# Buffers of attention moved, so that expert weights of pairs 1 and 2 load during it; one down matrix more held ahead

## The diff under test

Attention's data is arranged anew so that parts of W1, NORM and R are free earlier. A new buffer EX of 3,072 columns holds the probabilities, then the raw rows of the router, then a down matrix; the scratch for DMA descriptors is set to 4,096 bytes. `OUT_ORDER` changes the order of the output projections, since half 0 of `w_out` now lies in TMP and is loaded later. The pool masks are built at the start of the kernel, and the pool weights are loaded and scaled during layer 0's experts.

```diff
+        EX = sb("extra", 3072)
+        xs0 = R[:, 4096:8192].rearrange("p (b d) -> p b d", b=NB)
-        kv = W1[:, 8192:11264].rearrange("p (b c) -> p b c", b=NB)
+        kv4 = W1[:, 8192:11264].rearrange("p (k c) -> p k c", k=4)
+        kv2 = W1[:, 8192:11264].rearrange("p (k c) -> p k c", k=2)
-        wout = [W1[:, 4096 * h:4096 * h + 4096].rearrange("p (k n) -> p k n", k=KD) for h in range(2)]
+        wout = [w.rearrange("p (k n) -> p k n", k=KD) for w in (TMP[:, 0:4096], W1[:, 4096:8192])]
-        prob = R[:, 0:2048].rearrange("p (u h n) -> p u h n", u=2, h=2)
+        prob = EX[:, 0:2048].rearrange("p (u h n) -> p u h n", u=2, h=2)
-        rx = [x.rearrange("p (k t) -> p k t", k=KD) for x in xg]
+        rx = [EX[:, 1024 * s:1024 * s + 1024].rearrange("p (k t) -> p k t", k=KD) for s in range(2)]
+        dn_early = EX[:, 0:2048]
+        OUT_ORDER = [(0, 1), (1, 1), (0, 0), (1, 0), (2, 0), (2, 1), (3, 1), (3, 0)]
+        def early(l, i):
+            return (l, i) in ((0, 3), (1, 4))
+            def load_down_early(l, i):
+                e = l * NE + 2 * i
+                sp.dma_start(dn_early, wd_rows[e:e + 1].rearrange("a p f -> p (a f)")).then_inc(s_dnx, 16)
...
             load_wout(1)
+            sp.wait_ge(s_mt, 8)
+            load_down(0, 1, (0,))
+            sp.wait_ge(s_mean, 4)
+            load_down(0, 2)
+            sp.wait_ge(s_c4, 2)
+            load_gate_up(0, 2, 0, (1,))
             sp.wait_ge(s_pj, 20)
+            load_gate_up(0, 1, 0)
+            sp.wait_ge(s_yt, 4)
             load_wout(0)
             for l in range(LAYERS):
                 n = 1 + 2 * l
                 if l == 0:
                     sp.wait_ge(s_ob, NB)
-                    sp.dma_start(w_pool ...)
-                    sp.dma_start(pool_b, ...)
-                    sp.dma_start(pool_sc, ...)
-                    load_down(0, 1)
-                    load_down(0, 2)
+                    load_gate_up(0, 2, 0, (0,))
+                    load_down(0, 1, (1,))
                 for b in range(NB):
                     sp.wait_ge(s_xs[b], n)
-                    sp.dma_start(norm_dram[b * P:(b + 1) * P, :], xs[:, b, :]).then_inc(s_st, 16)
+                    sp.dma_start(norm_dram[b * P:(b + 1) * P, :], (xs if l else xs0)[:, b, :]).then_inc(s_st, 16)
                     if l == 0 and b == 0:
                         sp.wait_ge(s_op, 2 * NB - 1)
-                        load_gate_up(0, 1, 0)
-                if l == 0:
-                    sp.wait_ge(s_op, 2 * NB)
-                    load_gate_up(0, 1, 1)
+                        load_gate_up(0, 1, 1)
+                    if l == 0 and b == 2:
+                        sp.wait_ge(s_op, 2 * NB)
+                        load_gate_up(0, 2, 1)
...
                 sp.wait_ge(s_st, 16 * NB * (l + 1))
                 sp.wait_ge(s_lg, NB * (l + 1))
-                load_gate_up(l, 2, 0)
                 if l == 0:
+                    load_down_early(0, 3)
+                    sp.dma_start(w_pool ...)
+                    sp.dma_start(pool_b, ...)
+                    sp.dma_start(pool_sc, ...)
                     load_router(sp, 1)
-                load_gate_up(l, 2, 1)
+                else:
+                    load_gate_up(1, 2, 0)
+                    load_gate_up(1, 2, 1)
+                    load_down_early(1, 4)
...
# GpSimd, in experts(l)
+                    if l == 0 and 5 <= i <= 7:
+                        scale_pool_weights(i - 5)
...
# ScalarE, ahead of the first gate_rows_out
+            act.wait_ge(s_zst, 16)
...
# TensorE: the down product reads its first matrix from dn_early in the two early pairs
-                    down(dw, 0)
-                    down(dw, 1).then_inc(s_y, 1)
+                    down(dw, 0, first)
+                    down(dw, 1, first).then_inc(s_y, 1)
...
-    nc = _bacc.Bacc("TRN2", target_bir_lowering=False, num_devices=1)
+    nc = _bacc.Bacc("TRN2", target_bir_lowering=False, num_devices=1, dynamic_dma_scratch_size=4096)
```

More of the change, by code:

```diff
@@ L173, in build @@
         w_pool = R[:, 4096:6144].rearrange("p (c e) -> p c e", c=8)
-        band = R[:, 6144:6656].rearrange("p (g t) -> p g t", g=4)
-        band0 = R[:, 6656:7168].rearrange("p (g t) -> p g t", g=4)
+        band = EX[:, 2048:2560].rearrange("p (g t) -> p g t", g=4)
+        band0 = EX[:, 2560:3072].rearrange("p (g t) -> p g t", g=4)
         spill = spill_t[:, :].rearrange("p (g t) -> p g t", g=4)
         pool_b = R[:, 7168:8192]
-        pool_sc = TMP[:, 4864:5888]
+        pool_sc = R[:, 6144:7168]
         far_diag = TMP[:, 0:P]
@@ L192, in build, with kv_at @@
         UNITS = [(br, b, i) for b in range(NB) for br in range(2) for i in range(4)]
+        OUT_ORDER = [(0, 1), (1, 1), (0, 0), (1, 0), (2, 0), (2, 1), (3, 1), (3, 0)]
+        def kv_at(kind, b):
+            if kind in ("kw", "vw"):
+                c = 512 + 768 * (b // 2) + P * (b % 2)
+                return kv2[:, 0 if kind == "kw" else 1, c:c + P]
+            return kv4[:, ("kc", "vc", "ks", "vs").index(kind), b * P:(b + 1) * P]
         def first_key(br, b):
@@ L363, in extra, with down_loads, down_count @@
             return l == 1 and i == 3
-        def down_fill(l, i):
-            return slot_fill(l, i) - (1 if l == 1 and i > 3 and i % 3 == 0 else 0)
+        def early(l, i):
+            return (l, i) in ((0, 3), (1, 4))
+        def down_loads(l, i):
+            return 0 if extra(l, i) else 1 if early(l, i) else 2
+        def down_count(l, i):
+            w = SLOTS[l][i % 3]
+            return 16 * sum(down_loads(l2, i2) for l2 in range(l + 1) for i2 in range(MAIN)
+                            if SLOTS[l2][i2 % 3] == w and (l2, i2) <= (l, i))
         def half(l, i, h):
@@ L385, in x_ready @@
         def x_ready(n, b):
-            return [(s_x[b], 16), (s_x1, 2 * (b + 1)), (s_cb, b + 1), (s_x3, b + 1)][n]
+            return [(s_x[b], 16), (s_x1, (3, 4, 6, 8)[b]), (s_cb, b + 1), (s_x3, b + 1)][n]
         rt, at = {}, [0]
@@ L444, in load_win, with load_gate_up @@
                 sp.dma_start(dst, src).then_inc(s_w[ch], 16)
-            def load_gate_up(l, i, h):
+            def load_gate_up(l, i, h, ms=(0, 1)):
                 s = SLOTS[l][i % 3]
@@ L452, in load_gate_up @@
                     for m, rows in enumerate((wg_rows, wu_rows)):
+                        if m not in ms:
+                            continue
                         sp.dma_start(gu[s][:, h, m, :], rows[e + h:e + h + 1].rearrange("a p f -> p (a f)"))\
@@ L458, in load_gate_up, with load_down @@
                       .then_inc(s_gul[h][s], 16)
-            def load_down(l, i):
+            def load_down(l, i, which=(0, 1)):
                 s = SLOTS[l][i % 3]
-                for a in range(2):
+                for a in which:
                     e = l * NE + 2 * i + a
+                    if early(l, i) and a == 0:
+                        continue
                     sp.dma_start(dn[s][:, a, :], wd_rows[e:e + 1].rearrange("a p f -> p (a f)"))\
                       .then_inc(s_dnl[s], 16)
+            def load_down_early(l, i):
+                e = l * NE + 2 * i
+                sp.dma_start(dn_early, wd_rows[e:e + 1].rearrange("a p f -> p (a f)")).then_inc(s_dnx, 16)
             def load_down_half(l, i, h):
@@ L556, in _ @@
                 sp.wait_ge(s_lg, NB * (l + 1))
-                load_gate_up(l, 2, 0)
                 if l == 0:
+                    load_down_early(0, 3)
+                    sp.dma_start(w_pool.rearrange("p (g i) e -> p g i e", g=4),
+                                 t["w_pool"][0].rearrange("g (p i) e -> p g i e", i=2)).then_inc(s_poolw, 16)
+                    sp.dma_start(pool_b, t["b_pool"].rearrange("o g e -> o (g e)").to_broadcast([P, D]))\
+                      .then_inc(s_poolw, 16)
+                    sp.dma_start(pool_sc, t["pool_scale"].to_broadcast([P, D])).then_inc(s_poolw, 16)
                     load_router(sp, 1)
-                load_gate_up(l, 2, 1)
+                else:
+                    load_gate_up(1, 2, 0)
+                    load_gate_up(1, 2, 1)
+                    load_down_early(1, 4)
                 for i in range(3, MAIN):
@@ L673, in _ @@
             pool.sem_inc(s_const, 1)
+            g.memset(band0[:, 3, 16:P], 1.0 / 16)
+            for k in range(16):
+                ins = g.memset(band0[:, 3, k:k + 1], 1.0 / (k + 1))
+            link(ins)
+            for i, w in enumerate((2, 4, 8, 16)):
+                g.memset(band[:, i, :], 1.0 / w)
+                ins = g.memset(spill[:, i, :], 1.0 / w)
+                if w < 16:
+                    g.memset(band0[:, i, w:P], 1.0 / w)
+                    g.tensor_copy(band0[:, i, 0:w], band0[:, 3, 0:w])
+            link(ins)
+            for i, w in enumerate((2, 4, 8, 16)):
+                for m in (band, band0):
+                    select(m[:, i, :], 0.0, 0, [[1, P]], -1)
+                    select(m[:, i, :], 0.0, w - 1, [[-1, P]], 1)
```

(124 more changed lines are left out.)

## The program it belongs to

```python
for layer in range(2):
    xn = rms_norm(x, mix_norm[layer])
    if layer == 0:
        au, av, q, kc, vc, ks, vs, kw, vw, gl = split(xn @ w_in)
        ya = chunked_spatial_gating(au, av, a_v_gain, a_w_s, a_b_s)
        yb = native_sparse_attention(q, kc, vc, ks, vs, kw, vw, gl, ...)
        x = x + concat([ya, yb]) @ w_out
    else:
        x = x + multiscale_pool(xn, w_pool, b_pool, pool_scale)
    xn = rms_norm(x, ffn_norm[layer])
    # router: softmax over 4 groups, best group, its 2 best of 8 experts
    for g in range(4):                                   # w_gate, w_up: 1024x256, w_down: 256x1024 per expert
        h = silu(einsum('bsd,edf->bsef', xn, w_gate[g])) * einsum('bsd,edf->bsef', xn, w_up[g])
        y = y + einsum('bsef,efd->bsd', h * combine[:, :, g, :, None], w_down[g])
    x = x + y
```

## Baseline

| | before |
|---|---|
| time, median of 3 runs | 851.76 us (849.83 to 851.76) |
| span of the profiled execution | 847.7 us |
| PE (TensorE matmul) busy | 772.4 us, 91% |
| DVE / ACT / POOL busy | 253.6 / 247.4 / 100.8 us |
| DMA queue q1 (weights and rows) | 241.16 MB, 72.6% of 16 engines |
| DMA queue q0 (gathers and scatters) | 15.83 MB, 5.0% |

### One profiled run, no edit

How to read it: one execution, slowest core, us unless ns; L and a number is a source line. 1 busy time by engine, 2 the same in 40 slices (tenths; PEclk the granted TensorE clock), 3 DMA queues, 4 the chain that set the end, 5 groups by cost and what they waited for, 6 DMA issues and landing times.

```text
span 847.7 us, 10208 instructions
## 1 busy us (share of the span) xinstructions
PE 772.4 (91%) x3913; PEld 369.3 (44%) x3913; DVE 253.6 (30%) x587; ACT 247.4 (29%) x590; POOL 100.8 (12%) x168
## 2 busy tenths in 40 slices
PE   7999999999999989999887879799899998797976
PEld 6544544545555553333332323289333333332322
DVE  1011527674554173111010101363811111111116
ACT  4321346473343532122111112275112112111112
POOL 3000000000000711211101100040011111101011
PEclk9999999999999999999998989999999999899999
DMA  7996220020000799999999999999799999999997
GB/s 265 245 319 255 100 64 36 24 77 1 1 1 1 301 399 370 417 419 419 420 423 419 419 415 415 389 424 390 309 384 418 420 419 419 422 417 423 414 406 281
DMA packets 75825, 257.65 MB, mean 304 GB/s; under 512 B 27885, under 2 KB 29421, under 8 KB 55808
## 3 DMA queue, kind: packets, MB, share of 16 engines
q1 hardware_dynamic: 67136, 241.16, 72.6%
q0 software_dynamic: 8640, 15.83, 5.0%
HBM read 246.39 MB, written 26.21 MB: 322 GB/s over the span
## 4 chain that ended last, share of the span: by engine, by line
PE 77%; DMA 8%; DVE 5%; issue 4%; ACT 3%; SPq 3%; DVEq 0%; POOLq 0%
PE ps L1990 24%; PE ps L1698 12%; PE ps L2004 11%; PE ps L1850 6%; PE ps L1984 3%; DMA w_pair<-in_w_exp_up_dram 3%; PE ps L1763 3%; DMA rest<-in_w_exp_down_dram 3%; PE ps L1906 2%; PE ps L1775 2%; PE ps L1918 2%; PE ps L1956 2%; PE ps L2130 2%; PE ps L1680 2%; SPq L457 1%
## 5 line engine op out<-in xcount | busy, mean ns | idle before, releaser
L1990 PE MATMUL ps<-w_pair,tmp 128*64 128x512 f32 x704 | 167.4, 630 | 30.9 <-issue 18.1
L1990 PEld LDWEIGHTS ps<-w_pair,tmp 128*64 128x64 f32 x704 | 54.1, 145 | 130.2 <-issue 115.8
L1698 PE MATMUL ps<-w_pair,norm 128*128 128x512 f32 (+1 forms) x256 | 99.0, 546 | 0.4 <-ACT norm L845 0.4
L1138 DVE TENSOR_TENSOR tmp<-tmp,ps 128x256 f32<-128x256 f32 x32 | 13.5, 421 | 267.5 <-ACT tmp L1015 267.5
L1015 ACT ACTIVATE tmp<-ps 128x256 f32<-128x256 f32 x32 | 12.3, 384 | 255.8 <-PE ps L1990 255.8
L2004 PE MATMUL ps<-w_pair,tmp 128*64 128x512 f32 x336 | 76.7, 598 | 2.8 <-ACT tmp L1018 2.0
L1990 PE MATMUL ps<-norm,tmp 128*64 128x512 f32 x320 | 71.1, 595 | 7.0 <-issue 3.4
L1698 PEld LDWEIGHTS ps<-w_pair,norm 128*128 128x128 f32 x256 | 48.5, 192 | 47.5 <-issue 44.6
L695 POOL DMA_INDIRECT expert_rows<-tmp x30 | 30.2, 1005 | 315.0 <-DVE tmp L1559 315.0
L1850 PE MATMUL ps<-w_pair,norm 128*128 128x512 f32 x128 | 58.0, 593 | 0.0
L1559 DVE COPY tmp<-ps 128x512 f32<-128x512 f32 x30 | 20.8, 692 | 91.7 <-PE ps L2004 91.7
(11 more groups left out here) (259 smaller groups left out, 850.1 us busy)
## 6 DMA issues: line engine op xcount, KB each, us to landing
w_pair<-in_w_exp_gate_dram SPq DMA_DIRECT2D x44, 1024.0 KB, 22.5
w_pair<-in_w_exp_up_dram SPq DMA_DIRECT2D x44, 1024.0 KB, 24.9
w_pair<-in_w_exp_down_dram SPq DMA_DIRECT2D x38, 1024.0 KB, 26.1
rest<-in_w_exp_down_dram SPq DMA_DIRECT2D x22, 1024.0 KB, 23.7
norm<-in_w_exp_gate_dram SPq DMA_DIRECT2D x20, 1024.0 KB, 23.5
norm<-in_w_exp_up_dram SPq DMA_DIRECT2D x20, 1024.0 KB, 24.1
w_pair<-in_w_in_dram SPq DMA_DIRECT2D x4, 2048.0 KB, 13.5
norm<-expert_rows SPq DMA_DIRECT2D x16, 512.0 KB, 8.0
```

Source lines behind the costliest of these rows:

```text
L1698: ins = mm(bank(4 + i % 4)[:, 0:n], xT[:, k, b * P:(b + 1) * P], w[:, k, :], start=(k == 0), stop=(k == KD - 1))
L1990: ins = mm(bank(2)[64 * a:64 * a + 64, :], xgT[:, k, 64 * a:64 * a + 64], gu[w][:, a, :, k * FE:(k + 1) * FE], start=(k == 0), stop=(k == ...
```

## Expected

It took TensorE to bound attention and, from pair 8, the DMA to bound the expert stages. Gains of 1 + 2.5 + 2.5 = 6 us, kept as 5.5, gave 846.3 us, range 842.5 to 850.0.

## Measured

The edit saved 0.79% of the run time.

The changed kernel took 844.68 us (median of 4 runs, 844.22 to 846.57) beside 850.84 us before: ratio 0.9921, interval 0.9906 to 0.9936. Timed again with the same code it took 846.76 us (median of 6 runs) against 851.52 us: ratio 0.9933, interval 0.9913 to 0.9954. The gain is 5 to 6 us. The ten runs of the changed kernel fall in two groups, five at 844.2 to 844.8 us and five at 846.6 to 846.9 us.

A forecast was written before the change was run, and what follows sets the result against it.

The forecast's parts named there:

- 2.5 us for each: Expert stages: one early down matrix per layer, 1.05 MB at 420 GB/s, takes 2.5 us off a full queue.
- most of the 6 MB moved into attention: Loads of pairs 1 and 2 moved into attention: about 6 MB, mostly claimed not worth its bytes.
- the queue had almost caught up: Before the change, around pair 0's first gate/up half: queue 0.82 busy at 233 GB/s, so little left to gain.
- what was still queued when pair 0 began: Start of layer 0's experts: loads still queued before the change, counted as a gain of 1 us.
- layer 0's matrix as 2.5 us on top: Layer 0's pair 3: one down matrix loaded ahead of the buffer gate, 2.5 us added to the 1 us.
- The 0.5 us that the prediction took off for small delays: New output projection order and weights scaled between gathers: small delays, cutting the gain from 6 to 5.5 us.
- 81 GB/s between 610 and 614 us: Layer 1: the DMA's low rate there was taken as room for pair 4's early down matrix, worth 2.5 us.
- The other side: Smaller descriptor scratch stops gathers and scatters overlapping: 18.2 us per pair, not 15 to 17; slower by over 0.3%: 0.10.
- The price of 890 us: Whole kernel, both layers together, at about 890 us if gathers and scatters could not be in flight together.

## Afterwards

### Why the prediction was right, and the step that was not

The prediction was 846.3 us with 842.5 to 850.0; measured were 844.7 and 846.8 us in the two timings.

**The main cause.** It is the new buffer, in which one down matrix of layer 0's pair 3 and one of layer 1's pair 4 are loaded before pair 0 of their layer has run; after that, each further load waits for a buffer, and the weight queue is soon full. With both matrices taken out and all else kept, the kernel took 851.7 us, the time of the kernel before (ratio 1.0003, interval 0.9991 to 1.0016). With the one of layer 1 alone it took 849.4 us (0.9969). From layer 0's first expert product to its last gate/up half it is 215.5 us with the matrix and 218.0 without; from layer 1's first expert product to its last down half 199.7 and 202.1. The prediction had 2.5 us for each, 1.05 MB at 420 GB/s; the traces give 2.5 and 2.4 us. Layer 0's matrix needs the moved loads for it, as told below. The Trainium skill, DMA: Bandwidth & Descriptors, section Bandwidth, lists 425 GB/s for a 16 MB transfer; this trace's 420 GB/s over the expert stages is close to it.

**What a byte loaded ahead is worth.** The prediction said that most of the 6 MB moved into attention is not worth its bytes. That held: with the loads in attention and no extra matrix, the time is that of the kernel before. Its reason, that the queue had almost caught up, was a misreading. It rested on 233 GB/s from 318 to 320 us, but from 320 to 324 us the kernel before moved 415 GB/s, 1.66 MB, and pair 3's first load was issued only at 323.47 us. With the loads in attention it was 116 GB/s, 0.46 MB. So some 1.2 MB were still queued, 2.9 us at 420 GB/s (an estimate). They cost nothing because the queue is not yet full there: with the loads in attention it moved 116, 289, 337 and 398 GB/s in the four stretches of 4 us from 320 us on, and the leftover goes through in that gap.

**The step that failed.** The sum counted what was still queued when pair 0 began as a gain of 1 us by itself, and layer 0's matrix as 2.5 us on top, as separate terms. The first term is not there: layer 0's stage, from its first expert product to its last gate/up half, took 217.4 us in the kernel before (218.4 us in a second trace, with the small scratch) and 218.0 us with the loads moved and no matrix added, and the timing leaves it at most 0.8 us. The two belong together. With both matrices kept but the loads put back to the end of attention, the stage took 218.4 us and the kernel 851.5 us; with the loads put back and layer 1's matrix alone 218.7 and 851.4 us. So without the moved loads layer 0's matrix is worth 0.3 us, which is within the scatter of single traces, and not 2.5 us. The idea is that they empty the queue early enough for it. The direction is shown and the cause only in part: in the kernel with both matrices and the loads put back, SyncE was also held for 14 us by one issue, pair 3's second matrix was issued 7.9 us after the stage's start and not 4.7 us, and some 0.4 MB, about 1 us (an estimate), did not move in the next stretch.

**Luck in the number.** The 0.5 us that the prediction took off for small delays is not seen either: layer 0's stage begins at 319.3 us and at 319.8 us before. The missing 1 us and the unneeded 0.5 us partly cancel, and the two timings, 2.1 us apart, lie on either side of 846.3 us.

**Layer 1's room.** The prediction took 81 GB/s between 610 and 614 us as a sign that one more matrix would fit. In the 8 us around the same event the rate rose from 165 to 294 GB/s, which is 1.03 MB, the matrix itself. No load had to be moved for it: with the loads put back, layer 1's stage still took 199.3 and 199.6 us.

**The other side.** The fear was that a smaller scratch would keep a gather and a scatter from being in flight together. The kernel before with the small scratch alone took 851.8 us (ratio 0.9998), and its gathers still landed after 9.7 us. The price of 890 us was too low for its own assumption: 15 gathers of a layer at 18.2 us each are 273 us, where the stages took 217.4 and 202.1 us, which makes about 980 us (an estimate). The Trainium skill, SBUF — State Buffer, section SBUF size: 192, 224, or 256?, counts 16 KiB per partition for this scratch. The new buffer's 3,072 float32 columns are 12,288 bytes, and with the 4,096 bytes kept they come to 16 KiB; no run here shows the 16 KiB itself.

**What stays open.** By medians, layer 0's matrix is worth 4.7 or 2.6 us (849.4 us without it, 844.7 and 846.8 us with it), against 2.5 us in the traces. The fastest runs of each, 846.7 and 844.2 us, agree with the traces. Putting the loads back costs 2.0 us even with layer 1's matrix alone (851.4 against 849.4 us), and layer 0's stage shows 0.7 us of it. No trace shows the rest, and a trace is of one execution only: that of the kernel with the loads put back and both matrices is of the fastest of its twelve runs, 848.3 us where the median is 851.5 us.

### What to carry to other kernels

When buffers gate a queue that is full later on, ask how many bytes can be loaded before the gate opens, not how early they are loaded: bytes moved earlier within the same set of buffers gave 0 us here, one more buffer of 1.05 MB gave 2.4 to 2.5 us per layer. The moved loads paid only together with something new that was loaded behind them. Look for the stretch in which the DMA rate falls ahead of the gate and after it (here 81 GB/s, and 116 GB/s once the loads had moved, against 420), not at one short dip: 233 GB/s in 2 us hid a queue that went on at 415. Price the buffer by the rate of the full queue behind it. Judge such a change by the length of the stage, in more than one trace, beside the times of whole runs: those lie 2 us and more apart for one kernel, and one stage differed by 1 us between two traces.

### What the runs showed that I had not expected

**Filler products can end the wait that they fill.** In layer 1's route stage TensorE runs 18 products whose results nobody reads, to stay busy while VectorE works. In the kernel before they are over long before VectorE is:

```profile
588.45 3.73 PE L1680 MATMUL ps<-w_r,tmp 128*128 128x36 f32 x32
592.01 4.05 PE L1663 MATMUL ps<-masks 128*128 128x512 bf16 x18
597.39 0.25 PE L1944 MATMUL ps<-masks,tmp 128*32 128x1 bf16 x4 [1.33 <-DVE tmp L1138]
...
598.89 1.98 PE L1956 MATMUL ps<-x_rows,tmp 128*128 128x512 f32 x4 [0.45 <-DVE tmp L1466]
```

In the kernel with layer 1's early matrix alone the granted clock was 0.50 there, 1.2 GHz of 2.4, after TensorE had been busy for all of the 4 us ahead:

```profile
590.00:594.00 4.00, 4.00 (x33) 3.86 (x32) 1.43 (x6) 3.41 (x5) 0.00 (x0) 0.88 0.53 214
594.00:598.00 4.00, 3.78 (x12) 1.79 (x13) 2.85 (x15) 0.00 (x0) 0.00 (x0) 0.50 1.00 343
598.00:602.00 4.00, 4.00 (x27) 1.55 (x25) 1.97 (x11) 1.71 (x3) 0.00 (x0) 0.76 1.01 426
```

```profile
590.23 4.43 PE L1725 MATMUL ps<-w_r,extra 128*128 128x36 f32 x32
594.89 6.31 PE L1708 MATMUL ps<-masks 128*128 128x512 bf16 x17 [0.22 <-issue]
601.13 0.25 PE L1996 MATMUL ps<-masks,tmp 128*32 128x1 bf16 x4
```

The fillers (17 in this trace) take 6.31 us there, where 18 had taken 4.05, and the next product follows without waiting for VectorE, so now the fillers set the time. From layer 0's last gate/up half to layer 1's first expert product it is 73.9 us instead of 72.0. Of these 1.9 us, 0.9 lie between the first filler and the next product (6.24 us, 5.38 before), and 0.7 in the router's products ahead of them (4.43 us, 3.73 before). Such a fall doesn't come in every execution. Runs of one kernel that lie 2 us apart (844.3 and 846.8 us of the changed one) fit it, but only the profiled executions show the clock.

**An issue can hold its engine for long.** With the loads of pairs 1 and 2 put back to the end of attention, the issue of one 128 KB load of router weights took 13.99 us on SyncE and pushed pair 3's first load behind it; in the changed kernel the same issue took 4.49 us. It is no fixed price of that order: with the loads put back and layer 1's matrix alone it took 5.32 us and held up nothing. So a load's place in the order of issue can matter even if nobody waits for its data.
